# Order of the memory weights, chunk maximum in two halves and an earlier pool history load in a one-layer hybrid mixer

## The chip, the cores and the metric

One Trainium2 chip, eight cores, one program on each with its own part of the data and no exchange between them. The metric is the device time of the slowest core in microseconds, as the median over several executions.

## What is computed

One layer with three gated branches over the normalised input h. This is the reference, cut to what matters here:

```python
h = rmsnorm(x, g_pre)
proj = h @ w_in     # split: pv pz q k v o z ig fg cq cz ga gb gc
p = causal sliding means of pv over 2, 4, 8, 16 tokens, minus pv   # a sequence continues its 15 stored rows
ya = (group projection of p * silu(pz)) @ w_br_pool
# mLSTM, chunks of 128 tokens, 4 heads of 512, carry (C, n, m) from chunk to chunk
m = max(b + m0, max over s of dlog); w = exp(b[-1] - b + ig - m_new); decay = exp(b[-1] + m0 - m_new)
C_new = decay * C0 + sum(w * v k^T)
yb = (sigmoid(o) * mlstm(q, k, v, ig, fg) * silu(z)) @ w_br_mlstm
mk, mv = split(rmsnorm(mem, g_mem) @ w_mem_kv)      # 256 memory tokens
yc = (cross_attn(cq, mk, mv) * silu(cz)) @ w_br_mem
y = x + rmsnorm((sigmoid(ga)*ya + sigmoid(gb)*yb + sigmoid(gc)*yc) @ w_out, g_post)
```

Each core has 1,024 prompt rows and 128 rows of 16 sampled sequences (nine tiles of 128 rows), besides 1,024 earlier rows of its prompt (for the state that its half starts from), 256 memory rows, and the matrix memories (64 blocks of 1 MB) and cached keys and values of its 16 sequences.

## The kernel before

`schedule()` writes out one list of steps by hand. Every engine (TensorE, ScalarE, VectorE, GpSimd, SyncE) walks the same list and issues its own part of each step, waiting on semaphores for the others. So a step's place in the list sets its place on each engine's queue, and an engine that waits holds back all its later steps.

The order is: statistics, normalisation and transposes of the rows, among them the cross-attention queries (`cq`); then eight blocks, fb 0 to 7, each with `kt` (one 128-column piece of memory keys), `cz` (a gate piece, three groups of 384 rows, with one `norm` and one or more `gate` steps between them); `vm` (memory values, 512 columns at once, two groups) stands behind block 3 and block 7. Then `qx`, `chain 0` and `hp0`, and the four heads: keys `k`, `kp` and `vp` on the earlier rows, values, queries, `fa` and `fn`, `o`, `z`, and with head 3's z also the pool branch (`pv`, `pz`, `pl`, `grp`). At the end come the branch projections and the output projection.

`group(g, *sides)` in `schedule()` adds a matmul group and the side steps hung on it by `at(n, ...)`. Side steps are the softmax and attention over the memory (`sc`, `nrm`, `at`, `av`) and `chain 1` to `chain 4`, the gate arithmetic of the mLSTM. In `chain 3` VectorE (L1103 to L1145) runs 33 instructions of 4 elements per partition, each waiting for the one before it, for the running maximum over 16 chunks, then the weights `wall`, `dall`, `thr`, whose exponentials ScalarE takes in the same step (L900 to L906), and the scaled weights `wscb`. Jobs with due times (the sampled sequences: `kvl`, `sK`, `sV`, `cast`, `unit`, `preA` to `preC`, `post`) are put in as the groups go by.

Weights go through eight places of 128 columns each in `s_W` (1 MB of float32 in DRAM for a place, cast to bfloat16 by the transfer). `wkeys` is the order in which they are loaded; places are dealt round, a piece takes one and a block of four (`vm`, `k`, `v`, `o`, `z`, `out`) takes four. GpSimd issues a load (`w_load`, L1516) once the last group that used any of its places has ended, in the order of `wkeys` and on one queue. Before, `kt0 cz0 kt1 cz1 kt2 cz2 kt3 cz3` take places 0 to 7, `vm0` 0 to 3, `kt4 cz4 kt5 cz5` 4 to 7, `kt6 cz6 kt7 cz7` 0 to 3, `vm1` 4 to 7, and the first key block `k0` again 0 to 3, `v0` 4 to 7.

The pool branch of VectorE starts with a copy out of `hist` (the 15 stored rows, L1176). GpSimd loads `wpg` and then `hist` at step `pv 0 0` (L1570 to L1574); `hist` overlays a buffer of head 2's sampled rows, free after `post 2`.

Of the kernel before, what the change touches and what calls it, by code (L numbers as in the profile page):

```python
# [9 lines left out]
ALU = mybir.AluOpType  # L10
# [20 lines left out]
def schedule():  # L31
# [4 lines left out]
    s += [("stats", 9), ("norm", 8), ("cq", 5, 0), ("cq", 5, 1), ("stats", 10), ("norm", 9)]  # L36
    s += [("cq", fb, 2) for fb in range(4)] + [("stats", 11), ("norm", 10), ("cq", 4, 2), ("cq", 5, 2), ("stats", 12)]
    s += [("cq", fb, tg) for fb in (6, 7) for tg in range(3)]
    for fb in range(8):
        s += [("kt", fb), ("cz", fb, 0), ("norm", 11 + fb), ("cz", fb, 1)]  # L40
        if fb < 6:
            s.append(("stats", 13 + fb))
        s += [("gate", fb), ("cz", fb, 2)]
        if fb in (3, 7):
            s += [("vm", fb // 4, 0), ("vm", fb // 4, 1)]
        else:
            s += [("gate", 8 + n) for n in ((0, 1), (2, 3), (4, 5), (), (6,), (7,), (8,))[fb]]
    s += [("qx",), ("chain", 0), ("hp0",)]

    jobs = [(2.0, None, [("kvl", n) for n in range(4)])]  # L50
    for p in range(8):
# [29 lines left out]
    def at(n, *steps):  # L81
        side.setdefault(n, []).extend(steps)

    at(0, ("chain", 1)); at(2, ("chain", 2)); at(4, ("chain", 3)); at(12, ("chain", 4))
    for i in range(8):
        at(2 * i, ("sc", i)); at(2 * i + 1, ("nrm", i)); at(2 * i + 2, ("at", i)); at(2 * i + 3, ("av", i))
    for h in range(4):
# [47 lines left out]
    for i in range(NT):  # L135
        s.append(("out", 3, i))
        if i < 4:
            s.append(("out", 2, i + 5))
    return s


def kv_after(p):
# [25 lines left out]
def build():  # L168
# [27 lines left out]
    with ExitStack() as es:  # L196
# [52 lines left out]
        qx = at_("qx", 83968, [128, 8, 16, 32], BF16)  # L249
# [73 lines left out]
        def full(key):  # L323
            return s_full[use[key][0]], use[key][1]
# [13 lines left out]


        wkeys = [("cq", i) for i in range(8)]  # L340
        for i in range(8):
            wkeys += [("kt", i), ("cz", i)] + [("vm", i // 4)] * (i in (3, 7))
        for h in range(4):
            wkeys += [("k", h), ("v", h)] + [("q", h, dc) for dc in range(4)] + [("o", h), ("z", h)]
        for n in range(5):
# [104 lines left out]
        with nc.Block() as block:  # L450
# [379 lines left out]
            def _(act):  # L830
# [17 lines left out]
                for step in steps:  # L848
# [42 lines left out]
                    elif kind == "chain" and step[1] == 0:  # L891
# [5 lines left out]
                        act.activation(out=t1[:], in_=t1[:], func=AF.Exp, scale=-1.0).then_inc(s_g, 1)  # L897
                        act.wait_ge(s_g, 2)
                        act.activation(out=t1[:], in_=t1[:], func=AF.Ln, bias=1.0).then_inc(s_g, 1)
                    elif kind == "chain" and step[1] == 3:  # L900
                        act.wait_ge(s_g, 9)
                        act.activation(out=wall[:], in_=wall[:], func=AF.Exp).then_inc(s_g, 1)
                        act.wait_ge(s_g, 11)
                        act.activation(out=dall[:, 0:NCH, :], in_=dall[:, 0:NCH, :], func=AF.Exp).then_inc(s_g, 1)
                        act.wait_ge(s_g, 14)
                        act.activation(out=thr[:], in_=thr[:], func=AF.Exp, scale=-1.0).then_inc(s_g, 1)  # L906
                    elif kind == "sc" or kind == "sx":
                        i = step[1] if kind == "sc" else 8
# [150 lines left out]
            def _(dve):  # L1059
# [19 lines left out]
                ig = G[:, :, 0:4]  # L1079
                fg = G[:, :, 4:8]  # L1080

                def chain(k):
                    if k == 0:
                        dve.wait_ge(s_g, 3)
# [18 lines left out]
                    elif k == 3:  # L1103
# [3 lines left out]
                        dve.memset(m0[:], 0.0).then_inc(s_m0, 1)  # L1107
                        dve.wait_ge(s_m0, 1)
                        dve.wait_ge(*drained(("aT2",)))
                        n = 1  # L1110
                        for ch in range(16):
                            dve.tensor_tensor(out=Mp[:, ch, :], in0=amaxbc[:, ch, :], in1=m0[:, ch, :], op=ALU.max).then_inc(s_m0, 1)
                            n += 1
                            dve.wait_ge(s_m0, n)
                            nx = ch + 1 if ch < 15 else 17
                            dve.tensor_tensor(out=m0[:, nx, :], in0=blast[:, ch, :], in1=Mp[:, ch, :], op=ALU.add).then_inc(s_m0, 1)
                            n += 1
                            dve.wait_ge(s_m0, n)
                            if ch == 7:
                                dve.tensor_scalar(out=m0[:, 8, :], in0=m0[:, 8, :], scalar1=selc[:, 0:1], scalar2=None, op0=ALU.mult).then_inc(s_m0, 1)  # L1120
                                n += 1
                                dve.wait_ge(s_m0, n)
                        dve.wait_ge(s_m0s, 16)
                        dve.tensor_tensor(out=Mp[:, 16, :], in0=amaxbc[:, 16, :], in1=m0[:, 16, :], op=ALU.max).then_inc(s_m0, 1)
                        dve.wait_ge(s_m0, n + 1)
                        dve.tensor_tensor(out=small[:, 0:4], in0=blast[:, 16, :], in1=Mp[:, 16, :], op=ALU.add).then_inc(s_g, 1)
                        dve.tensor_tensor(out=wall[:], in0=aall[:], in1=Mp[:], op=ALU.subtract).then_inc(s_g, 1)
                        dve.wait_ge(s_g, 10)
                        dve.tensor_tensor(out=dall[:, 0:NCH, :], in0=m0[:, 0:NCH, :], in1=Mp[:], op=ALU.subtract).then_inc(s_g, 1)
                        dve.wait_ge(s_g, 12)  # L1130
                        dve.memset(dall[:, NCH, :], 1.0).then_inc(s_g, 1)
                        dve.tensor_tensor(out=thr[:], in0=ball[:], in1=Mp[:], op=ALU.add).then_inc(s_g, 1)
                        dve.wait_ge(s_g, 15)
                        dve.tensor_tensor(out=dsrc[:], in0=dall[:, 16, :].unsqueeze(1).broadcast_to([128, 16, 4]),
                                          in1=sel8.unsqueeze(2).broadcast_to([128, 16, 4]), op=ALU.mult).then_inc(s_g, 1)
# [377 lines left out]
            def _(pool):  # L1513
# [37 lines left out]
                for at, step in enumerate(steps):  # L1551
                    kind = step[0]
                    while queue and max(wstep[k] for k in wbefore[queue[0]]) <= at:
                        k = queue.pop(0)
                        behind = max(wbefore[k], key=lambda o: wstep[o])
                        pool.wait_ge(*full(wlast[behind]))
                        w_load(k)
                    if kind == "kvl":
                        n = step[1]
                        if n == 0:  # L1560
                            pool.wait_ge(s_hn, 19)
                            pool.wait_ge(s_sq, 19)
                            pool.wait_ge(s_qx, 5)
                        elif n == 8:
                            pool.wait_ge(*full(("av", 7, 1)))
                            pool.wait_ge(s_yc, 16 * 8)
                        if 4 <= n < 8 or n >= 13:
                            pool.wait_ge(*kv_free(n))
                        kv_load(n)
                    elif step == ("pv", 0, 0):  # L1570
                        pool.wait_ge(*full(("fn", 3)))
                        pool.dma_start(out=wpg[:].rearrange("p g d -> p (g d)"), in_=wpg_d).then_inc(s_wpg, 16)
                        pool.wait_ge(*full(("post", 2)))
                        pool.dma_start(out=hist[:].rearrange("p f j r -> p (f j r)"), in_=spT).then_inc(s_hist, 16)  # L1574
                    elif kind == "out" and step[1] == 3 and step[2] < 4:
                        i = step[2]
                        pool.wait_ge(s_yo[i], 16)
                        pool.dma_start(out=xr[i][0][0], in_=xm[(i + 5) * 128:(i + 6) * 128, :]).then_inc(s_xlate[i], 16)
# [3 lines left out]
            def _(sp):  # L1582
# [9 lines left out]
                for step in steps:  # L1592
# [26 lines left out]
                    elif step == ("chain", 3):  # L1619
                        sp.wait_ge(s_m0, 1)  # L1620
                        sp.dma_start(out=m0[:, 16, :], in_=bass.AP(sm.tensor, 0, [[4, 16], [0, 8], [1, 4]])).then_inc(s_m0s, 16)
                        sp.wait_ge(s_g, 8)
                        sp.dma_start(out=mp, in_=m0[0:1, 17, :]).then_inc(s_mo, 16)
                        sp.dma_start(out=ms, in_=bass.AP(small, 0, [[16 * 8, 16], [1, 4]])).then_inc(s_mo, 16)
# [193 lines left out]
```

## Time and profile before

| | us |
|---|---|
| median of 3 runs | 2343.58 |
| lowest, highest run | 2340.79, 2573.65 |
| the profiled execution, its own time | 2335.52 |
| its span on the slowest core (core 7) | 2333.6 |
| spans of the eight cores | 2303.3 to 2333.6 |

The profile is one execution, told for core 7. Its times count from the first instruction on that core. "PE" is TensorE, "DVE" VectorE, "ACT" ScalarE, "POOL" GpSimd; nearly all matmuls are issued from one helper line, L474, so groups are told apart by their tiles and shapes.

### The profile page before, as it was taken

The page shows a single profiled execution, that of the slowest core. Times are in us where ns is not written, and L with a number is a line of the kernel's source. Part 1 is how long each engine was busy: PE and PEld are TensorE (multiplying, and loading weights), DVE is VectorE, ACT ScalarE, POOL GpSimd, SP SyncE. Part 2 cuts the span into 40 slices and gives each one's busy share as a digit, 9 for nine tenths or more (in the row PEclk, how much of TensorE's full clock was granted, in tenths as well). Part 3 has the DMA queues.
Part 4 walks back from the last instruction along what each step waited for, and adds up shares of the span by engine and source line. Part 5 has one row for each costly group of instructions (what it writes and reads, how often), then busy time and mean ns, then how long its engine had stood idle before and what let it go on. Part 6 is the DMA issues. An engine that isn't in the chain of part 4 may idle for free.

```text
span 2333.6 us, 37032 instructions; the slowest of 8 cores (2303.3 to 2333.6 us)
## 1 busy us (share of the span) xinstructions
PE 2183.9 (94%) x13338; PEld 1165.9 (50%) x13338; DVE 797.6 (34%) x1575; ACT 614.9 (26%) x1004; POOL 119.7 (5%) x220
## 2 busy tenths in 40 slices
PE   4997899999999899899999978899999999999998
PEld 2664454544444444444444444456666666666543
DVE  3422422044332542324434357662222222222215
ACT  3363331143213432134331343321111111111122
POOL 1000001100000000000000000000000000000000
PEclk9998899999999999999999998999999999999999
DMA  9989658954888658883567677967434343433546
GB/s 262 223 176 183 121 112 152 148 89 135 224 219 212 143 162 228 215 216 88 196 199 211 155 181 175 252 162 203 73 64 72 65 71 66 70 67 64 132 103 234
DMA packets 84687, 357.24 MB, mean 153 GB/s; under 512 B 10258, under 2 KB 18194, under 8 KB 62866
## 3 DMA queue, kind: packets, MB, share of 16 engines
q0 software_dynamic: 39552, 139.64, 36.7%
q1 hardware_dynamic: 40066, 196.89, 25.3%
q10 hardware_dynamic: 4896, 18.35, 2.3%
q8 instruction: 114, 1.87, 0.3%
q14 instruction: 59, 0.48, 0.1%
HBM read 395.45 MB, written 95.29 MB: 210 GB/s over the span
## 4 chain that ended last, share of the span: by engine, by line
PE 80%; DMA 8%; DVE 6%; issue 3%; ACT 2%; DVEq 1%; SPq 0%; POOL 0%; ACTq 0%; POOLq 0%
PE ps L474 76%; DMA s_C0f<-sC 4%; DMA s_hist<-spT 1%; PE ps L481 1%; DVE s_sA L1192 1%; DVE s_gbc L1386 1%; DMA s_xt<-xm 1%; DVE s_C0f L1433 1%; DMA mv<-s_kvf 1%; ACT s_C0b L997 1%; PE ps L773 1%; PE ps L640 1%; ACT s_Cb L982 1%; PE ps L767 1%; DVE s_pT L1197 0%
## 5 line engine op out<-in xcount | busy, mean ns | idle before, releaser
L474 PE MATMUL ps<-s_hT,s_W 128*128 128x384 bf16 x4608 | 802.9, 331 | 12.5 <-DVE s_hT L1246 7.9
L474 PEld LDWEIGHTS ps<-s_hT,s_W 128*128 128x128 bf16 x4608 | 452.6, 99 | 321.5 <-issue 38.9
L474 PE MATMUL ps<-s_W,s_hT 128*128 128x512 bf16 x2304 | 531.1, 387 | 22.5 <-DMA s_W<-w_in 13.0
L474 PEld LDWEIGHTS ps<-s_W,s_hT 128*128 128x128 bf16 x2304 | 224.2, 99 | 298.5 <-issue 55.3
L1433 DVE SCALAR_TENSOR_TENSOR s_C0f<-s_C0f,s_dsall,ps 128x512 f32<-128x512 f32 x256 | 174.1, 742 | 229.4 <-PE ps L773 228.9
L474 PE MATMUL ps<-s_W,s_hp 128*128 128x512 bf16 x1024 | 225.6, 379 | 0.0
L839 ACT ACTIVATE s_bs<-ps 128x384 bf16<-128x384 f32 x144 | 70.7, 491 | 547.3 <-PE ps L474 547.3
L1481 DVE TENSOR_TENSOR s_bt<-ps,s_bs 128x384 f32<-128x384 f32 x96 | 53.6, 558 | 323.9 <-PE ps L474 323.9
L997 ACT CAST s_C0b<-s_C0f 128x2048 bf16<-128x2048 f32 x64 | 121.2, 1894 | 156.4 <-DMA s_C0f<-sC 151.2
L474 PEld LDWEIGHTS ps<-s_W,s_hp 128*128 128x128 bf16 x1024 | 98.5, 98 | 118.5 <-issue 4.0
L1516 POOL DMA_DIRECT2D s_W<-w_in x112 | 63.0, 565 | 1621.1 <-PE ps L474 1524.8
L474 PE MATMUL ps<-s_yTm,s_W 128*128 128x384 bf16 x768 | 132.6, 326 | 0.0
L474 PE MATMUL ps<-s_W,s_MG 128*128 128x512 bf16 x576 | 124.5, 379 | 1.8 <-DVE s_MG L1488 1.8
L1063 DVE CAST s_R<-ps 128x512 bf16<-128x512 f32 (+2 forms) x80 | 46.7, 584 | 190.4 <-PE ps L474 190.4
L474 PEld LDWEIGHTS ps<-s_yTm,s_W 128*128 128x128 bf16 x768 | 75.1, 98 | 49.7
L474 PEld LDWEIGHTS ps<-s_W,s_MG 128*128 128x128 bf16 x576 | 56.3, 98 | 69.9 <-issue 2.1
L982 ACT ACTIVATE s_Cb<-s_gbc,s_dall 128x512 bf16<-128x512 f32 x112 | 75.4, 722 | 47.8 <-DVE s_gbc L1386 47.3
L1386 DVE SCALAR_TENSOR_TENSOR s_gbc<-s_gbc,s_dall,ps 128x512 f32<-128x512 f32 x128 | 86.8, 741 | 0.0
L1475 DVE TENSOR_TENSOR s_acc<-ps,s_bs 128x384 f32<-128x384 f32 x48 | 26.8, 558 | 148.7 <-PE ps L474 145.9
L839 ACT ACTIVATE s_R<-ps 128x512 bf16<-128x512 f32 x64 | 38.0, 596 | 130.4 <-PE ps L474 130.2
L474 PE MATMUL ps<-s_yTc,s_W 128*128 128x384 bf16 x384 | 70.2, 326 | 0.0
L474 PE MATMUL ps<-s_yTp,s_W 128*128 128x384 bf16 x384 | 70.2, 326 | 0.0
(237 smaller groups left out, 1469.3 us busy)
## 6 DMA issues: line engine op xcount, KB each, us to landing
s_C0f<-sC SPq DMA_DIRECT2D x64, 1024.0 KB, 10.2
Cs<-s_C0f SPq DMA_DIRECT2D x64, 1024.0 KB, 5.9
s_W<-w_in POOLq DMA_DIRECT2D x96, 512.0 KB, 9.1
s_W<-w_in POOLq DMA_DIRECT2D x16, 2048.0 KB, 21.7
s_hp<-hps ACTq DMA_DIRECT2D x32, 512.0 KB, 7.2
s_xt<-xm SPq DMA_DIRECT2D x9, 1024.0 KB, 16.1
s_xt<-xp SPq DMA_DIRECT2D x8, 1024.0 KB, 9.8
s_KV<-ckT POOLq DMA_DIRECT2D x16, 512.0 KB, 16.0
```

What stands on the lines that cost most here:

```text
L474: ins = pe.matmul(out, lhsT=lhs[n], rhs=rhs[n], start=(n == 0), stop=(n == len(lhs) - 1))
L481: ins = pe.transpose(out=out[0:a.shape[1], c:c + a.shape[0]], in_=a, identity=ident[0:a.shape[0], 0:a.shape[0]])
L640: ins = pe.matmul(ps[bk][32 * g:32 * g + 32, hh * 256:(hh + 1) * 256], lhsT=qx[:, k, j, :], rhs=KV[kv_place(n0_ + q)[0]][:, c0:c0 + 256], ...
L839: act.activation(out=dst, in_=ps[b][:] if src is None else src, func=func, scale=scale).then_inc(s_drn[b], 1)
L982: act.activation(out=Cb[:, kc, :], in_=Cst[:, kc, :], func=AF.Copy, scale=dall[:, 9 + i, h:h + 1]).then_inc(s_cb, 1)
L997: act.copy(out=C0b[u % 2][:], in_=C0f[u % 3][:]).then_inc(s_c0b, 1)
L1063: dve.tensor_copy(out=dst, in_=ps[b][:] if src is None else src).then_inc(s_drn[b], 1)
L1386: dve.scalar_tensor_tensor(out=Cst[:, kc, :], in0=Cst[:, kc, :], scalar=dall[:, ch, h:h + 1], in1=ps[b][:], op0=ALU.mult, op1=ALU.add).the ...
L1433: dve.scalar_tensor_tensor(out=C0f[u % 3][:, g, :], in0=C0f[u % 3][:, g, :], scalar=dsall[:, 4 * g + r, h:h + 1], in1=ps[b][:], op0=ALU.mu ...
L1475: dve.tensor_tensor(out=at_acc[:], in0=ps[b][:, 0:TG], in1=bs[tg][:], op=ALU.mult).then_inc(s_drn[b], 1)
L1481: dve.tensor_tensor(out=bt2[q % 2][:], in0=ps[b][:, 0:TG], in1=bs[tg][:], op=ALU.mult).then_inc(s_drn[b], 1)
L1516: pool.dma_start(out=dst, in_=src).then_inc(s_W[wslot[k]], 16)
```

## The change

The weights of the first stage are loaded, and their steps done, in an order of their own (`first_weights()`): `kt0 kt1 cz0 kt2 cz1 kt3 cz2 kt4 vm0 kt5 cz3 kt6 cz4 vm1 kt7 cz5 cz6 cz7`. By the dealing of places `vm0`, `vm1` and `k0` now all take places 0 to 3, and `kt7 cz5 cz6 cz7` take 4 to 7, followed there by `v0`. The gate arithmetic is cut into steps 1 to 8, hung on other groups: the maximum over chunks 0 to 7 in `chain 3`, over 8 to 15 in `chain 5`, the differences in `chain 6`, all three exponentials in `chain 7`, the rest in `chain 8`. `hp0` (the first three loads of earlier rows) moves behind the fourth key group. `wpg` is loaded at step `o 3 0` and `hist` at `preC 3`.

```diff
@@ -36,16 +36,19 @@
     s += [("stats", 9), ("norm", 8), ("cq", 5, 0), ("cq", 5, 1), ("stats", 10), ("norm", 9)]
     s += [("cq", fb, 2) for fb in range(4)] + [("stats", 11), ("norm", 10), ("cq", 4, 2), ("cq", 5, 2), ("stats", 12)]
     s += [("cq", fb, tg) for fb in (6, 7) for tg in range(3)]
-    for fb in range(8):
-        s += [("kt", fb), ("cz", fb, 0), ("norm", 11 + fb), ("cz", fb, 1)]
-        if fb < 6:
-            s.append(("stats", 13 + fb))
-        s += [("gate", fb), ("cz", fb, 2)]
-        if fb in (3, 7):
-            s += [("vm", fb // 4, 0), ("vm", fb // 4, 1)]
+    for k in first_weights():
+        if k[0] == "kt":
+            s.append(k)
+        elif k[0] == "vm":
+            s += [("vm", k[1], 0), ("vm", k[1], 1)]
         else:
-            s += [("gate", 8 + n) for n in ((0, 1), (2, 3), (4, 5), (), (6,), (7,), (8,))[fb]]
-    s += [("qx",), ("chain", 0), ("hp0",)]
+            fb = k[1]
+            s += [("cz", fb, 0), ("norm", 11 + fb), ("cz", fb, 1)]
+            if fb < 6:
+                s.append(("stats", 13 + fb))
+            s += [("gate", fb), ("cz", fb, 2)]
+            s += [("gate", 8 + n) for n in ((0, 1), (2, 3), (4,), (5,), (6,), (7,), (8,), ())[fb]]
+    s += [("qx",), ("chain", 0)]
 
     jobs = [(2.0, None, [("kvl", n) for n in range(4)])]
     for p in range(8):
@@ -81,7 +84,9 @@
     def at(n, *steps):
         side.setdefault(n, []).extend(steps)
 
-    at(0, ("chain", 1)); at(2, ("chain", 2)); at(4, ("chain", 3)); at(12, ("chain", 4))
+    at(0, ("chain", 1)); at(1, ("chain", 2)); at(2, ("chain", 3)); at(3, ("hp0",)); at(12, ("chain", 4))
+    for i in range(4):
+        at(3 + i, ("chain", 5 + i))
     for i in range(8):
         at(2 * i, ("sc", i)); at(2 * i + 1, ("nrm", i)); at(2 * i + 2, ("at", i)); at(2 * i + 3, ("av", i))
     for h in range(4):
@@ -139,6 +144,12 @@
     return s
 
 
+def first_weights():
+
+    names = "kt0 kt1 cz0 kt2 cz1 kt3 cz2 kt4 vm0 kt5 cz3 kt6 cz4 vm1 kt7 cz5 cz6 cz7"
+    return [(n[:2], int(n[2])) for n in names.split()]
+
+
 def kv_after(p):
 
     if p < 2:
@@ -338,8 +349,7 @@
 
 
         wkeys = [("cq", i) for i in range(8)]
-        for i in range(8):
-            wkeys += [("kt", i), ("cz", i)] + [("vm", i // 4)] * (i in (3, 7))
+        wkeys += first_weights()
         for h in range(4):
             wkeys += [("k", h), ("v", h)] + [("q", h, dc) for dc in range(4)] + [("o", h), ("z", h)]
         for n in range(5):
@@ -897,12 +907,10 @@
                         act.activation(out=t1[:], in_=t1[:], func=AF.Exp, scale=-1.0).then_inc(s_g, 1)
                         act.wait_ge(s_g, 2)
                         act.activation(out=t1[:], in_=t1[:], func=AF.Ln, bias=1.0).then_inc(s_g, 1)
-                    elif kind == "chain" and step[1] == 3:
-                        act.wait_ge(s_g, 9)
+                    elif kind == "chain" and step[1] == 7:
+                        act.wait_ge(s_g, 11)
                         act.activation(out=wall[:], in_=wall[:], func=AF.Exp).then_inc(s_g, 1)
-                        act.wait_ge(s_g, 11)
                         act.activation(out=dall[:, 0:NCH, :], in_=dall[:, 0:NCH, :], func=AF.Exp).then_inc(s_g, 1)
-                        act.wait_ge(s_g, 14)
                         act.activation(out=thr[:], in_=thr[:], func=AF.Exp, scale=-1.0).then_inc(s_g, 1)
                     elif kind == "sc" or kind == "sx":
                         i = step[1] if kind == "sc" else 8
@@ -1079,6 +1087,22 @@
                 ig = G[:, :, 0:4]
                 fg = G[:, :, 4:8]
 
+                def chunk_max(first):
+
+                    n = 1 if first == 0 else 18
+                    for ch in range(first, first + 8):
+                        dve.tensor_tensor(out=Mp[:, ch, :], in0=amaxbc[:, ch, :], in1=m0[:, ch, :], op=ALU.max).then_inc(s_m0, 1)
+                        n += 1
+                        dve.wait_ge(s_m0, n)
+                        nx = ch + 1 if ch < 15 else 17
+                        dve.tensor_tensor(out=m0[:, nx, :], in0=blast[:, ch, :], in1=Mp[:, ch, :], op=ALU.add).then_inc(s_m0, 1)
+                        n += 1
+                        dve.wait_ge(s_m0, n)
+                        if ch == 7:
+                            dve.tensor_scalar(out=m0[:, 8, :], in0=m0[:, 8, :], scalar1=selc[:, 0:1], scalar2=None, op0=ALU.mult).then_inc(s_m0, 1)
+                            n += 1
+                            dve.wait_ge(s_m0, n)
+
                 def chain(k):
                     if k == 0:
                         dve.wait_ge(s_g, 3)
@@ -1107,29 +1131,20 @@
                         dve.memset(m0[:], 0.0).then_inc(s_m0, 1)
                         dve.wait_ge(s_m0, 1)
                         dve.wait_ge(*drained(("aT2",)))
...
+                        chunk_max(0)
+                    elif k == 5:
+                        chunk_max(8)
+                    elif k == 6:
                         dve.wait_ge(s_m0s, 16)
                         dve.tensor_tensor(out=Mp[:, 16, :], in0=amaxbc[:, 16, :], in1=m0[:, 16, :], op=ALU.max).then_inc(s_m0, 1)
-                        dve.wait_ge(s_m0, n + 1)
+                        dve.wait_ge(s_m0, 35)
                         dve.tensor_tensor(out=small[:, 0:4], in0=blast[:, 16, :], in1=Mp[:, 16, :], op=ALU.add).then_inc(s_g, 1)
                         dve.tensor_tensor(out=wall[:], in0=aall[:], in1=Mp[:], op=ALU.subtract).then_inc(s_g, 1)
-                        dve.wait_ge(s_g, 10)
                         dve.tensor_tensor(out=dall[:, 0:NCH, :], in0=m0[:, 0:NCH, :], in1=Mp[:], op=ALU.subtract).then_inc(s_g, 1)
-                        dve.wait_ge(s_g, 12)
+                        dve.tensor_tensor(out=thr[:], in0=ball[:], in1=Mp[:], op=ALU.add).then_inc(s_g, 1)
+                    elif k == 8:
+                        dve.wait_ge(s_g, 14)
                         dve.memset(dall[:, NCH, :], 1.0).then_inc(s_g, 1)
-                        dve.tensor_tensor(out=thr[:], in0=ball[:], in1=Mp[:], op=ALU.add).then_inc(s_g, 1)
                         dve.wait_ge(s_g, 15)
                         dve.tensor_tensor(out=dsrc[:], in0=dall[:, 16, :].unsqueeze(1).broadcast_to([128, 16, 4]),
                                           in1=sel8.unsqueeze(2).broadcast_to([128, 16, 4]), op=ALU.mult).then_inc(s_g, 1)
@@ -1567,9 +1582,10 @@
                         if 4 <= n < 8 or n >= 13:
                             pool.wait_ge(*kv_free(n))
                         kv_load(n)
-                    elif step == ("pv", 0, 0):
+                    elif step == ("o", 3, 0):
                         pool.wait_ge(*full(("fn", 3)))
                         pool.dma_start(out=wpg[:].rearrange("p g d -> p (g d)"), in_=wpg_d).then_inc(s_wpg, 16)
+                    elif step == ("preC", 3):
                         pool.wait_ge(*full(("post", 2)))
                         pool.dma_start(out=hist[:].rearrange("p f j r -> p (f j r)"), in_=spT).then_inc(s_hist, 16)
                     elif kind == "out" and step[1] == 3 and step[2] < 4:
@@ -1619,6 +1635,7 @@
                     elif step == ("chain", 3):
                         sp.wait_ge(s_m0, 1)
                         sp.dma_start(out=m0[:, 16, :], in_=bass.AP(sm.tensor, 0, [[4, 16], [0, 8], [1, 4]])).then_inc(s_m0s, 16)
+                    elif step == ("chain", 6):
                         sp.wait_ge(s_g, 8)
                         sp.dma_start(out=mp, in_=m0[0:1, 17, :]).then_inc(s_mo, 16)
                         sp.dma_start(out=ms, in_=bass.AP(small, 0, [[16 * 8, 16], [1, 4]])).then_inc(s_mo, 16)
```

## Rows read from the trace of the kernel before

**Rows 1.** The page's first part, busy time of the engines
```profile
PE 2183.9 (94%) x13338; PEld 1165.9 (50%) x13338; DVE 797.6 (34%) x1575; ACT 614.9 (26%) x1004; POOL 119.7 (5%) x220
```

**Rows 2.** TensorE's waits: us in total, times, longest
```profile
PE ps L767 <- ACT s_C0b L997: 30.9, 9, 6.3
...
PE ps L474 <- DMA s_W<-w_in: 13.0, 1, 13.0
PE ps L474 <- DVE s_rr_ L1367: 8.5, 1, 8.5
PE ps L474 <- ACT s_aTt L834: 8.2, 1, 8.2
...
PE ps L640 <- ACT s_ea L923: 2.9, 1, 2.9
```

**Rows 3.** TensorE's timeline: start, us, what, idle before
```profile
112.98 1.91 PE L474 MATMUL ps<-s_memhT,s_W 128*128 128x256 bf16 x16
...
158.75 7.07 PE L474 MATMUL ps<-s_W,s_memhT 128*128 128x512 bf16 x32
...
210.23 7.07 PE L474 MATMUL ps<-s_W,s_memhT 128*128 128x512 bf16 x32
230.31 5.04 PE L474 MATMUL ps<-s_W,s_hT 128*128 128x512 bf16 x16 [13.01 <-DMA s_W<-w_in]
...
266.86 1.86 PE L474 MATMUL ps<-s_aTt,s_Vp 128*128 128x128 bf16 x16 [8.23 <-ACT s_aTt L834]
...
273.41 5.68 PE L474 MATMUL ps<-s_W,s_hT 128*128 128x512 bf16 x16
```

**Rows 4.** GpSimd's timeline, weight loads: start, us, what
```profile
136.19 0.75 POOL L1516 DMA_DIRECT2D s_W<-w_kv  x1 [21.98 <-PE ps L474]
...
167.92 0.56 POOL L1516 DMA_DIRECT2D s_W<-w_in  x1
...
210.95 0.75 POOL L1516 DMA_DIRECT2D s_W<-w_in  x1 [21.39 <-PE ps L474]
```

**Rows 5.** The first two of these loads in short windows: KB in SBUF, us to landing
```profile
s_W<-w_kv POOLq DMA_DIRECT2D x1, 2048.0 KB, 21.7
...
s_W<-w_in POOLq DMA_DIRECT2D x1, 512.0 KB, 21.6
```

**Rows 6.** Windows: stretch, its us, engines' busy us, clock, DMA share, GB/s
```profile
124.00:128.00 4.00, 4.00 (x58) 3.17 (x55) 2.62 (x5) 2.80 (x4) 0.00 (x0) 1.00 0.02 5
...
136.00:210.00 74.00, 74.00 (x704) 50.60 (x701) 21.71 (x39) 38.93 (x57) 5.73 (x10) 1.00 0.98 190
```

**Rows 7.** TensorE's waits on core 5, 0 to 350 us
```profile
PE ps L474 <- DMA s_W<-w_kv: 0.6, 1, 0.6
```

**Rows 8.** TensorE's timeline around a short wait
```profile
1248.13 7.97 PE L474 MATMUL ps<-s_hT,s_W 128*128 128x384 bf16 x48
...
1262.60 10.35 PE L474 MATMUL ps<-s_hT,s_W 128*128 128x384 bf16 x48
```

**Rows 9.** VectorE's timeline in chain 3, first and late
```profile
254.44 0.16 DVE L1112 TENSOR_TENSOR s_Mp<-s_amaxbc,s_m 128x4 f32<-128x4 f32 x1 [0.17 <-DVE s_m L1107]
...
263.04 0.16 DVE L1116 TENSOR_TENSOR s_m<-s_blast,s_Mp 128x4 f32<-128x4 f32 x1
...
268.71 1.29 DVE L1075 TENSOR_REDUCE s_mx<-ps 128x2 f32<-128x512 f32 x2
```

**Rows 10.** The chain that ended last, one piece: start, us, what
```profile
1366.51 31.50 DMA s_hist<-spT
```

**Rows 11.** VectorE's timeline, first pool step
```profile
1398.11 0.24 DVE L1176 COPY s_ux<-s_hist 128x240 bf16<-128x240 bf16 x1 [13.63 <-DMA s_hist<-spT]
```

**Rows 12.** TensorE's timeline behind it
```profile
1400.75 0.58 PE L474 MATMUL ps<-s_R,s_kT 128*128 128x128 bf16 x4 [8.50 <-DVE s_rr_ L1367]
...
1402.74 5.05 PE L474 MATMUL ps<-s_hT,s_W 128*128 128x384 bf16 x16
```

**Rows 13.** Windows, as in rows 6
```profile
1320.00:1340.00 20.00, 19.35 (x111) 9.05 (x110) 7.17 (x21) 8.61 (x13) 0.00 (x0) 0.95 0.36 74
```

More of the change, by code:

```diff
@@ L1109, in chain @@
                         dve.wait_ge(*drained(("aT2",)))
[L1110 to L1122, printed above, removed]
+                        chunk_max(0)
+                    elif k == 5:
+                        chunk_max(8)
+                    elif k == 6:
                         dve.wait_ge(s_m0s, 16)
                         dve.tensor_tensor(out=Mp[:, 16, :], in0=amaxbc[:, 16, :], in1=m0[:, 16, :], op=ALU.max).then_inc(s_m0, 1)
-                        dve.wait_ge(s_m0, n + 1)
+                        dve.wait_ge(s_m0, 35)
                         dve.tensor_tensor(out=small[:, 0:4], in0=blast[:, 16, :], in1=Mp[:, 16, :], op=ALU.add).then_inc(s_g, 1)
                         dve.tensor_tensor(out=wall[:], in0=aall[:], in1=Mp[:], op=ALU.subtract).then_inc(s_g, 1)
-                        dve.wait_ge(s_g, 10)
                         dve.tensor_tensor(out=dall[:, 0:NCH, :], in0=m0[:, 0:NCH, :], in1=Mp[:], op=ALU.subtract).then_inc(s_g, 1)
-                        dve.wait_ge(s_g, 12)
+                        dve.tensor_tensor(out=thr[:], in0=ball[:], in1=Mp[:], op=ALU.add).then_inc(s_g, 1)
+                    elif k == 8:
+                        dve.wait_ge(s_g, 14)
                         dve.memset(dall[:, NCH, :], 1.0).then_inc(s_g, 1)
-                        dve.tensor_tensor(out=thr[:], in0=ball[:], in1=Mp[:], op=ALU.add).then_inc(s_g, 1)
                         dve.wait_ge(s_g, 15)
```

## The prediction

> **What bounds the kernel now.** I read the page's busy times first: TensorE is busy for 94% of the span [rows 1], so only its remaining 150 us, and the matmuls that run slowly after a wait, can be won. The list of TensorE's waits says where they lie [rows 2]. Three parts belong to this change: 13.0 us for a block of weights, 8.2 + 2.9 us for ScalarE's `aTt` and `ea`, and 8.5 us for VectorE's `rr_`. The largest entry, 30.9 us in 9 waits for state blocks (`C0b`), is not touched. TensorE's timeline places them [rows 3]: the weights are those of `k0` (start 230.31), the ScalarE wait ends at 266.86, and groups right behind a wait are slow: 5.04 and 5.68 us, where two groups of the same shape take 7.07 us, so 3.5 each.
>
> Two per cent of 2343.6 us, 47 us, is about what a measurement of this kernel can tell from no change.
>
> **Part 1: the key block.** GpSimd issued `k0` at 210.95 [rows 4], when TensorE was done with the fourth and last piece in places 0 to 3, and 6.4 us before it was done with everything (217.3); the load takes until 230.31. In the new order `k0` takes the places of `vm1` and so is issued when `vm1` has been used, with kt7, cz5, cz6, cz7 still to compute. From the timeline, four blocks kt + cz take 158.75 − 112.98 = 45.8 us [rows 3], some 1.75 of each the kt, so a cz block is some 9.7 us. The cover is 1.75 + 3 × 9.7 = 31 us against the 19.4 us that the load took. Its wait of 13.0 us goes, and the slow first group's 1.5 us with it: −14.4 us.
>
> **What that brings: later memory weights.** All loads are on one queue, and from 136 to 210 us the transfer engines are busy for 0.98 of the time [rows 6]. So the same bytes in another order make something else late. Rate: `vm0` landed at 136.19 + 21.7 = 157.9, the eighth single piece behind it (cz7) at 167.92 + 21.6 = 189.5 [rows 4, 5]: 31.6/8 = 3.95 us for a place. Now by hand. Cz0 starts at 116.5, kt2 ends at 128.1, and `vm0` (4 places) is issued then, 8 us earlier than before, into a time when the engines are nearly idle (0.02 from 124 to 128 [rows 6]). TensorE wants it after cz1, kt3, cz2, kt4, at 151.0: 22.9 us later, against 21.7 measured. One more row load of 1 MB falls in that time, at up to 4 us, so it lands at 150 to 154: 1.5 us late. Behind it on the queue are kt5, cz3, kt6, cz4 (wanted at 158, 160, 169 and 171) and then `vm1`, eight places, 8 × 3.95 = 31.6 us after `vm0`: 184 to 188. TensorE wants `vm1` at 180.4, or 182 with the first delay. I take 5 us for both waits together. Core 5 already waited 0.6 us for a memory block in the old order [rows 7], so this limit is near. After it kt7, cz5 to cz7 land one each 4 us, each before its turn, and `k0` some 16 us after cz7, about 219 against a need at 222.
>
> A wait also slows the matmuls behind it: after a wait of 5 us, 48 of them took 10.35 us where 48 had taken 7.97 [rows 8], 2.4 us. I add 3 us: **+8 us** (bounds 0, all in time, and +17, twice the waits plus the slow groups).
>
> A sentence from the Trainium skill would make this term nothing: "DMA: Bandwidth & Descriptors", Bandwidth, has about 2 us and then the bytes at 436 GB/s for one core alone and about 358 GB/s a core with both cores of a memory streaming; by an estimate from the latter a block of 4 MB takes 13.7 us and twelve places from 128.1 end at 165, well before 180.4, and the sum would be 8 us better. Here the block took 21.7 us [rows 5].
>
> `v0` is issued only at 222 to 227 (before at 218) and takes its places alone, so it lands by 247, as before; it is first used some 50 us behind the start of the keys. The four cached-key blocks behind it need one place time each, so the second lands at 250 to 256, and `sK 0` wants it at about 257: 0, at most +4.
>
> **Part 2: the chunk maximum.** In `chain 3` VectorE runs the 33 small instructions from 254.44 to 263.2, and gets to the next softmax maximum only at 268.71, 14.3 us later [rows 9]. ScalarE stood in the same step for `wall`, with the attention copy `aTt` queued behind it, and TensorE behind that. The waits of 8.2 and 2.9 us and the slow work behind them (1.86 for 1.06, 5.68 for 3.5, and the like at `sK`) make 14.8 us. Halved, VectorE does 4.6 us, then `sc 1`'s maximum (1.4), then 4.3 us, then the normalisation; the 3.5 us of `chain 8` run while a key group runs. ScalarE gets its exponentials behind both, with its inputs ready. By the bank ring of six, the group `k 0 4` needs a bank of `sc 1`: free at 4.6 + 0.6 + 1.4 + 1.0 = 7.6 to 7.9 us after `chain 3`'s transpose, wanted at 5.9. That is 2.0 us, and the later steps fit to within 0.3. So 14.8 becomes 2.3: **−12.5 us** (bounds −4, should both halves still stand together in front of TensorE, and −14.8). `chain 0` now comes straight before a key group that doesn't wait; TensorE has that group of 3.5 us to do while ScalarE and VectorE take about as long, so 0 to 0.5. `hp0`'s issues on ScalarE, 1.5 us, go behind `k 0 3`, at a time when the first `kp` is still six groups away; its transfers push the cached keys by less than 4 us, the bound above.
>
> **Part 3: the history.** The load was issued at 1366.51 behind four weight pieces and `wpg` and took 31.5 us [rows 10]. VectorE waited 13.63 us for it [rows 11], holding the mLSTM's `rr_` behind it; TensorE waited 8.5, then 0.9, and had a slow group (5.05 for 2.6) [rows 12]. In the new kernel the load is issued at about 1317, when the transfers are 0.36 busy [rows 13], and is there long before. VectorE's two steps, 2.1 us from 1398.11 to the first `rr_` at 1400.2, go to 1384.5; `rr_` is then bound by its matmul at 1389.5. 1400.2 − 1389.5 = **−11 us** (bounds −6, when the state blocks become what is late, and −13.6, the whole wait). `wpg` goes behind the block of z weights at 1280, and the state block loaded then isn't needed until 1335: nothing.
>
> The sum: −14.4 + 8 − 12.5 − 11 = −30 us. Against the profiled execution: 2335.5 − 30 = 2305.5. That execution was 8.1 us under the median of the runs, 2343.6, so the forecast for the median is 2313.6, a ratio of 0.987.
>
> **The rivals.**
> Weights in time (20%): `vm0` starts on idle engines and the queue keeps a rate of 3.6 or less; the +8 goes, gain 38, 2305.6. For it: the 0.02. Against: 0.98 behind it, and core 5. By the rate that the Trainium skill states, as above, it would come out so.
> Weights pay back all of it (14%): the waits for the two memory blocks take 15 us; gain 23, 2320.6. For it: rows 7, and that the wait removed only measures one end of a full queue.
> The history's gain is eaten by the state blocks (10%): loads of 1 MB, each wanted as the pool groups get shorter, are what TensorE waits for behind 1437; should those not move earlier with the units, only 0 to 3 of the 11 us stay; gain 20, 2323. Against: each load is issued at the end of an earlier unit, so they move together.
> Halves no better (7%): VectorE's order is the same amount of work with only one maximum between; gain 22, 2322.
> Slower (4%): the weight queue, with the row loads and the stores now in the way of all of it, falls behind for good. Twenty places lie from `vm0` to `k0`, so `k0` lands at 128 + 2 + 20R; it begins to cost more than all parts bring when it is over 25 us behind 230.3, at R = 6.3 us for a place. At 7 us it is 270, 40 late: 15 us slower, 2358. Against it is the 3.95.
> The forecast itself has 45%.
>
> The range: 2300 is weights in time and the whole history wait; 2330 is waits of 17 us with 4 us for cached keys and 6 instead of 11. For over 2% faster, 47 us would be needed, more than all three parts without any new wait (40): 4%. Over 2% slower needs R near 8: 2%. The rest, 94%, is within 2%.
>
> **What would show it.** TensorE's waits: no entry of 13 us for `w_in` in front of the first key group, but one or two for `w_kv` with 3 to 8 us in all; `vm0`'s first group near 151 to 154 and `vm1`'s near 184 to 188; the first key group at 222 to 228; the first `sK` near 257. VectorE's chunk maximum in two runs of 16 with one maximum between. No wait for `hist`, its load under 20 us. The forecast is wrong if the `w_kv` waits are over 15 us, if the wait for `aTt` comes back at over 5 us, or if waits for `C0b` behind 1400 grow by about what the history gives.

## The result and the profile after

| | before | after |
|---|---|---|
| median, us | 2342.18 (4 runs) | 2313.18 (4 runs, 2309.52 to 2315.84) |
| span of the slowest core in the profiled execution | 2333.6 | 2307.8 |
| mean span of the eight cores | 2323.1 | 2301.7 |

The ratio is 0.9888, with a 95% interval of 0.9874 to 0.9901: 26 us less, 1.1%. The forecast was 2313.6 us, from 30 us less. Some executions of every kernel run some per cent longer, at a lower granted clock on some cores: the ratios leave them out (so 26 us stands beside medians that are 29 apart), and where only the profile of such an execution is at hand, below for `hist` alone and the quarters, nothing but two short stretches is read from it.

The slowest core is now core 1 (before, core 7). TensorE's waits there, in us in total, times and longest:

```profile
PE ps L777 <- ACT s_C0b L1005: 32.9, 7, 6.6
...
PE ps L491 <- DVE s_ea L1299: 4.8, 1, 4.8
...
PE ps L484 <- DMA s_W<-w_kv: 1.8, 2, 1.6
...
PE ps L484 <- DMA s_W<-w_in: 1.7, 1, 1.7
...
PE ps L575 <- DVE s_lf L1109: 0.7, 1, 0.7
```

Against [rows 2], the 13.0, 8.5, 8.2 and 2.9 us are gone. In their place stand 3.5 us for weights, 4.8 for `ea` and 0.7 for `lf`, with another 0.9 behind it. The waits for state blocks (`C0b`) are where they were: 32.9 us on this core, 30.9 on core 7 before. Now TensorE's timeline on core 1 (start, us, instruction, idle before it):

```profile
152.85 7.07 PE L484 MATMUL ps<-s_W,s_memhT 128*128 128x512 bf16 x32 [0.23 <-DMA s_W<-w_kv]
...
163.38 2.76 PE L484 MATMUL ps<-s_hT,s_W 128*128 128x384 bf16 x16 [1.71 <-DMA s_W<-w_in]
...
185.85 7.07 PE L484 MATMUL ps<-s_W,s_memhT 128*128 128x512 bf16 x32 [1.59 <-DMA s_W<-w_kv]
...
222.98 3.62 PE L484 MATMUL ps<-s_W,s_hT 128*128 128x512 bf16 x16
227.32 0.41 PE L575 MATMUL ps<-s_lf,s_call 128*128 128x64 f32 x2 [0.72 <-DVE s_lf L1109]
...
229.23 1.03 PE L484 MATMUL ps<-s_KTp,s_cqT 128*128 128x256 bf16 x8 [0.89 <-issue]
...
251.30 1.01 PE L491 MATMUL ps<-s_identb,s_ea 128*128 128x128 bf16 x8 [4.84 <-DVE s_ea L1299]
252.10 1.91 PE L484 MATMUL ps<-s_KTp,s_cqT 128*128 128x256 bf16 x8
253.81 4.50 PE L484 MATMUL ps<-s_W,s_hT 128*128 128x512 bf16 x16
...
260.12 3.63 PE L484 MATMUL ps<-s_W,s_hT 128*128 128x512 bf16 x16
```

On this core the two memory blocks start at 152.9 and 185.9, in the stretches that the prediction gave (151 to 154 and 184 to 188). The group behind a wait of 1.6 or 1.7 us takes its usual 7.07 or 2.76 us. The first key group starts with no wait, at 222.98; on core 7, where it started at 230.31 [rows 3], it is now at 219.32. Over the eight cores it starts at 216.8 to 223.9, on five of them ahead of the 222 to 228 that had been given. Behind the 4.84 us wait three pieces are slow, 1.01, 1.91 and 4.50 for 0.61, 1.04 and 3.62.

The history, on core 7, the core of [rows 10 to 12] (its issue to landing, then VectorE's first pool step):

```profile
s_hist<-spT POOLq DMA_DIRECT2D x1, 480.0 KB, 18.3
```
```profile
1348.78 0.25 DVE L1191 COPY s_ux<-s_hist 128x240 bf16<-128x240 bf16 x1
```

18.3 us instead of 31.5. The load was issued at 1280.11, so it had landed some 50 us before the copy, which has no wait of its own.

Single cores scatter by 10 us and more in the long stretch of state blocks, so the parts are read from the starts of four groups in TensorE's timeline: the first key group (A), the key group behind the first `sK` (B), the first pool group (C) and the first branch group (D). Each number is the mean of the eight cores ("the mean core" from here on) in one profiled execution of the kernel. From D to the output projection it is 623.35 us in every kernel of this study.

```
us, mean of 8 cores     A        A to B    B to C     C to D
before                228.95     44.91    1083.00    206.97
after                 220.74     37.73    1084.27    199.12
difference             -8.2      -7.2       +1.3       -7.9
forecast               -5        -13.9       0        -11
```

### The profile page after: what moved, and what is told of

Same layout as the page of the kernel before. It is cut to its first block, busy times and chain, and to the rows that moved or that the text cites. A ratio compares the mean times of both kernels' runs of the same rounds, so it can differ in the third digit from the quotient of the medians.

```text
span 2307.8 us, 37029 instructions; the slowest of 8 cores (2291.2 to 2307.8 us)
## 1 busy us (share of the span) xinstructions
PE 2177.2 (94%) x13338; PEld 1162.5 (50%) x13338; DVE 797.5 (35%) x1575; ACT 613.9 (27%) x1004; POOL 119.7 (5%) x220
## 4 chain that ended last, share of the span: by engine, by line
PE 80%; DMA 7%; DVE 5%; issue 4%; ACT 3%; DVEq 1%; SPq 0%; ACTq 0%; POOLq 0%
PE ps L484 76%; DMA s_C0f<-sC 4%; PE ps L491 1%; DMA s_W<-w_kv 1%; DMA s_xt<-xm 1%; DVE s_gbc L1401 1%; DVE s_sA L1207 1%; DVE s_C0f L1448 1%; ACT s_C0b L1005 1%; PE ps L783 1%; ACT s_Cb L990 1%; PE ps L650 1%; PE ps L777 1%; DMA Cs<-s_C0f 1%; ACT s_sqj L865 0%
## 5 line engine op out<-in xcount | busy, mean ns | idle before, releaser
L484 PE MATMUL ps<-s_W,s_hT 128*128 128x512 bf16 x2304 | 525.3, 384 | 9.3 <-DVE s_by L1394 6.4
```

The lines of the kernel that those rows point to most:

```text
L484: ins = pe.matmul(out, lhsT=lhs[n], rhs=rhs[n], start=(n == 0), stop=(n == len(lhs) - 1))
```

## The experiments

**Each part alone, on the kernel before.** The first takes `first_weights()` into `schedule()` and `wkeys` and nothing else:

```diff
-        for i in range(8):
-            wkeys += [("kt", i), ("cz", i)] + [("vm", i // 4)] * (i in (3, 7))
+        wkeys += first_weights()
```

> The kernel before with the new order of the memory weights alone. Theory (the load for the first key block is off the path, memory blocks are late by little): no wait of 13 us before the first key group, which starts 7 to 9 us earlier (219 to 223 on the cores), w_kv and w_in waits of 1 to 5 us in all, the 8.2 and 2.9 us waits in chain 3 unchanged; sixth key group's successor (the group behind the first sK) 8 to 12 us earlier, time 2330 to 2336, 8 to 12 us less than before. Rival (given back: v0 and the cached keys come as much later as the keys came earlier, and TensorE waits for them at sK): less than 4 us gained at that group and in the time.

Measured: a ratio to the kernel before of 0.9902 (0.9871 to 0.9933). A is at 222.32, 6.6 us earlier, and A to B 43.91, 1.0 less; C to D 206.73. In A to B the first group is no longer slow, but `chain 0` is now late: the waits of 0.72 us for `lf` and 0.88 behind it stand here on every core, as in the changed kernel, and in none of the cores of the next run, which keeps the old order. The 8.2 and 2.9 us of `chain 3` stand as before. TensorE waits 3.7 us for weights on the mean core, where it was 11.6. So B comes 7.6 us earlier (expected 8 to 12, and 7 to 9 for A), well over the rival's 4: the order's gain is not given back at `sK`.

The second has the change's gate steps, with the code behind them, and the move of `hp0`:

```diff
-    at(0, ("chain", 1)); at(2, ("chain", 2)); at(4, ("chain", 3)); at(12, ("chain", 4))
+    at(0, ("chain", 1)); at(1, ("chain", 2)); at(2, ("chain", 3)); at(3, ("hp0",)); at(12, ("chain", 4))
+    for i in range(4):
+        at(3 + i, ("chain", 5 + i))
```

> The kernel before with the gate arithmetic cut in steps 1 to 8, the halves, and hp0 moved; weights and history as before. Theory (the wait for aTt came from VectorE's 14.3 us in one step): the 13 us wait for k0 stays, the waits of 8.2 and 2.9 us become one of 4 to 5 us for ea, the group behind the first sK starts 6 to 8 us earlier; time 6 to 8 us less. Rival (ScalarE is held by the stores of mv, which land at 241, and not by the arithmetic): the gate steps now come earlier than these stores have landed, a wait for ea of 8 us or more stands at the first attention transpose, and 0 to 3 us are gained.

Measured: 0.9941 (0.9905 to 0.9977). A 228.38, as before; A to B 36.96, 8.0 us less. The wait for `ea` is 4.8 us on every core, though the stores of `mv` are where they were. The theory holds.

The third has the two loads moved:

```diff
-                    elif step == ("pv", 0, 0):
+                    elif step == ("o", 3, 0):
...
+                    elif step == ("preC", 3):
                         pool.wait_ge(*full(("post", 2)))
...
```

> The kernel before with wpg loaded at step o 3 0 and hist at preC 3, nothing else. Theory (the wait for hist is on the path and what follows moves with it): no VectorE wait for hist, no TensorE wait for rr_; from the first pool group to the first branch group 8 us less on the mean core, 11 on the cores that waited 13 us; time 8 to 11 us less. Rival (the state blocks are what is late behind it): TensorE's waits for C0b grow by 6 us or more on every core, and the time is 0 to 4 us less.

Measured: 0.9966 (0.9917 to 1.0015), which alone tells nothing. The stretches do: C to D is 199.20, 7.8 us less, A to B is 45.18, unchanged. VectorE's wait for `hist` was 5 to 16 us over the cores and kernels that had it, 10.6 on the mean core before; it is gone. TensorE's waits for `C0b` within C to D are 10.4 us on the mean core, for 9.2 before and 9.4 in the changed kernel; with the order alone, where the history is as late as before, they are 9.9. So at most some 1 us goes there, which the scatter covers, and not 6 or more.

**Is the history late by its place on the queue?** Two kernels, again made from the kernel before: `hist` issued ahead of `wpg` in the same step, and `hist` at `preC 3` with `wpg` left where it was.

```diff
                     elif step == ("pv", 0, 0):
+                        pool.wait_ge(*full(("post", 2)))
+                        pool.dma_start(out=hist[:].rearrange("p f j r -> p (f j r)"), in_=spT).then_inc(s_hist, 16)
...
-                        pool.wait_ge(*full(("post", 2)))
-                        pool.dma_start(out=hist[:].rearrange("p f j r -> p (f j r)"), in_=spT).then_inc(s_hist, 16)
```

> The kernel before with hist issued ahead of wpg, both still at step pv 0 0. Theory (the 31.5 us are the four weight pieces and wpg in front of hist on one queue, some 4 us for each megabyte): hist lands 4 to 5 us sooner after the first pool group, VectorE's wait for it falls from 10.6 us on the mean core to 6 to 7, and the stretch from the first pool group to the first branch group from 207 to 203 to 204.5 us. Rival (the transfer is late because of the state blocks, not its place on the queue): wait and stretch as before.

C to D 202.26, 4.7 us less; VectorE's wait 7.1 us on the mean core, for 10.6. The wait is just over the range and the stretch just under it. Swapping two loads thus brings over half of the part's gain.

```diff
                     elif step == ("pv", 0, 0):
...
+                    elif step == ("preC", 3):
                         pool.wait_ge(*full(("post", 2)))
...
```

> The kernel before with hist at preC 3 and wpg left at pv 0 0. Theory (hist alone was on the path, wpg is first used some 60 us later): no wait for hist and the stretch at 199 to 200 us, as with both moved. Rival (taking wpg out of the way of the state blocks is part of the gain): 201 to 204 us.

C to D 198.94, and no wait for `hist`. So moving `wpg` as well brings nothing more (199.20 with both). Both theories hold: the place behind `wpg` is worth 4.7 us, and the rest comes with the earlier issue. In the changed kernel `hist` still stands behind four weight pieces, but lands in 18.3 us.

**What sets the rate of the weights.** In the changed kernel, the stores of the earlier rows and their loads are cut to an eighth, so that this kernel leaves out seven eighths of their values:

```diff
-                        act.dma_start(out=hp[n % 3][:], in_=hps[n % 8]).then_inc(s_hl[n % 3], 16)
+                        act.dma_start(out=hp[n % 3][0:16, :], in_=hps[n % 8][0:16, :]).then_inc(s_hl[n % 3], 16)
...
-                        sp.dma_start(out=hps[t - 11], in_=hp[(t - 11) % 3][:]).then_inc(s_hps[(t - 11) % 3], 16)
+                        sp.dma_start(out=hps[t - 11][0:16, :], in_=hp[(t - 11) % 3][0:16, :]).then_inc(s_hps[(t - 11) % 3], 16)
```

> The changed kernel with the stores of the transposed earlier rows (hps, eight of 512 KB between 120 and 225 us) and their later loads cut to the first 16 of 128 partitions; the remaining partitions of the loaded tiles keep older rows, so the state and outputs that rest on the earlier rows are of other data. Theory (the weight queue's rate in the memory stage is what the transfer engines leave it, 3.95 us for a place, and the waits for w_kv and w_in follow from it): with 0.45 MB less to move per block, places land faster, 3.4 to 3.7 us each, and the waits for w_kv and w_in before the first key group fall from 3 to 4 us to under 1.5 us on the mean core. Rival (the queue is limited by itself, at a fixed rate for a casting load): waits and rate are the same as before.

The waits for weights before A are 0.95 us on the mean core, for 2.6 in the changed kernel, and A is 1.8 us earlier, 218.93. `vm1` on core 1, from issue to landing, in the changed kernel and in this one:

```profile
s_W<-w_kv POOLq DMA_DIRECT2D x1, 2048.0 KB, 25.1
```
```profile
s_W<-w_kv POOLq DMA_DIRECT2D x1, 2048.0 KB, 21.3
```

Over the eight cores `vm1` took 24.0 us and now takes 21.0; `vm0` was not faster (21.5 and 22.1). From the landing of `vm0` to that of `vm1`, eight places, it was 32.9 us and is 29.9, so 4.1 and 3.7 us for a place, where 3.4 to 3.7 had been expected. Bytes of another queue thus set a good part of this wait, and the weight queue isn't held at a rate of its own. By the Trainium skill ("DMA: Bandwidth & Descriptors", Queues, rings and completion order) an engine goes round the queues that have work for it, packet by packet. The trace agrees as far as it shows this: with fewer bytes on the other queue the block took 3.8 us less on core 1.

**The wait for `ea`.** VectorE's timeline in the changed kernel, core 1:

```profile
238.01 0.16 DVE L1094 TENSOR_TENSOR s_Mp<-s_amaxbc,s_m 128x4 f32<-128x4 f32 x1 [0.25 <-DVE s_m L1131]
...
242.68 1.29 DVE L1083 TENSOR_REDUCE s_mx<-ps 128x2 f32<-128x512 f32 x2 [0.17 <-DVE s_m L1102]
...
244.15 0.15 DVE L1094 TENSOR_TENSOR s_Mp<-s_amaxbc,s_m 128x4 f32<-128x4 f32 x1
...
248.14 0.16 DVE L1098 TENSOR_TENSOR s_m<-s_blast,s_Mp 128x4 f32<-128x4 f32 x1
248.69 1.29 DVE L1311 TENSOR_TENSOR s_yTa<-ps,s_yTa 128x512 bf16<-128x512 f32 x2 [0.38 <-DVE s_m L1098]
249.89 0.17 DVE L1295 RECIPROCAL s_mx<-s_mx 128x4 f32<-128x4 f32 x1
250.17 0.87 DVE L1299 TENSOR_SCALAR s_ea<-s_ea,s_mx 128x256 bf16<-128x256 bf16 x4
```

First half, one maximum, second half, then the product of `av 0`, and only then the normalisation on which TensorE's transpose waits. Four kernels, all made from the changed one, take this apart. The first puts `nrm` in front of `av`:

```diff
-        at(2 * i, ("sc", i)); at(2 * i + 1, ("nrm", i)); at(2 * i + 2, ("at", i)); at(2 * i + 3, ("av", i))
+        at(2 * i + 1, ("nrm", i))
+    for i in range(8):
+        at(2 * i, ("sc", i)); at(2 * i + 2, ("at", i)); at(2 * i + 3, ("av", i))
```

> The changed kernel with VectorE's normalisation of tile i (nrm) put before the product of tile i-1 (av) in the same side step. Theory (TensorE's 4.8 us wait at the second attention transpose is VectorE's queue: second half of the maximum, then av's product of 1.3 us, then nrm): the wait is 3.5 to 3.7 us, 1.2 to 1.3 shorter, on every core, and the time the same within its interval. Rival (a bank of the ring holds TensorE there): the wait stays at 4.8.

The wait is 3.5 us on every core: the theory. A to B is 35.72, 2.0 us less, as the slow pieces behind it shrink too, from 1.9 us on the mean core to 1.2; on three cores nothing is slow behind the 3.5 us.

The second has the second half and what follows two groups later:

```diff
-        at(3 + i, ("chain", 5 + i))
+        at(5 + i, ("chain", 5 + i))
```

> The changed kernel with chain 5, 6, 7 and 8 two groups later (at side steps 5 to 8 instead of 3 to 6). Theory (the wait of 4.8 us at the second attention transpose is the second half standing in VectorE's queue in front of nrm 1): it is 0 to 0.5 us, the stretch from the first key group to the one behind the first sK takes 31 to 33 us on the mean core (37.7 in the changed kernel), 5 to 6.5 us less, and the time is 5 us less at most. Rival (any eight steps of the maximum between two attention steps cost a wait): the wait stands at the next transpose instead, and the stretch is 36 us or more.

```profile
246.90 0.61 PE L491 MATMUL ps<-s_identb,s_ea 128*128 128x128 bf16 x8 [1.33 <-DVE s_ea L1299]
```

A to B is 32.37, 5.4 us less, in the range; the wait is 1.3 us, not 0 to 0.5, and no transpose behind it is slow. So the second half was 3.5 us of the wait of 4.8, and the 1.3 that are left are what `av 0` took in the first of these kernels; the first half still stands in front of `nrm 1` too. Time 2305.14, ratio to the kernel before 0.9788 (0.9723 to 0.9852).

The third keeps that later place of steps 5 to 8 and has the maximum in four parts, with two more steps, 9 and 10, for the second and third:

```diff
+    at(3, ("chain", 9)); at(4, ("chain", 10))
     for i in range(4):
-        at(3 + i, ("chain", 5 + i))
+        at(5 + i, ("chain", 5 + i))
...
-                    n = 1 if first == 0 else 18
-                    for ch in range(first, first + 8):
+                    n = 1 + 2 * first + (first >= 8)
+                    for ch in range(first, first + 4):
...
```

> The changed kernel with the maximum in four parts of four chunks, at side steps 2, 3, 4 and 5, and chain 6, 7 and 8 at 6, 7 and 8. Theory: no wait for ea at all, the stretch from the first key group to the one behind the first sK 31 to 32.5 us. Rival (VectorE's total work in these steps is the limit, however cut): 34 us or more.

A to B 31.63, in the range; a wait for `ea` of 0.6 us is left on every core, where none had been expected. Against the kernel with two later halves the quarters bring 0.7 us; the later place had brought 5.4. The ratio is 0.9815 (0.9707 to 0.9923).

The fourth hangs every step of the gate arithmetic but `chain 4` one group later (the diff is against the third):

```diff
-    at(0, ("chain", 1)); at(1, ("chain", 2)); at(2, ("chain", 3)); at(3, ("hp0",)); at(12, ("chain", 4))
-    at(3, ("chain", 9)); at(4, ("chain", 10))
+    at(1, ("chain", 1)); at(2, ("chain", 2)); at(3, ("chain", 3)); at(3, ("hp0",)); at(12, ("chain", 4))
+    at(4, ("chain", 9)); at(5, ("chain", 10))
     for i in range(4):
-        at(5 + i, ("chain", 5 + i))
+        at(6 + i, ("chain", 5 + i))
```

> The kernel with quarters, and every step of the gate arithmetic one group later (chain 1 behind the second key group). Theory (the 0.7 us wait for lf and the 0.9 us behind it come from chain 0, for which one key group of 3.5 us is too little cover): no wait for lf, the stretch 29.5 to 31 us, 1.5 us less than with quarters alone. Together against the changed kernel: 7 to 8 us less up to that group, a time of 2303 to 2309. Rival (the later end of the arithmetic is waited for by the first scaled values, wsc, or at chain 4): a wait of 2 us or more for s_wsc or s_dsrc, and no gain over quarters.

A to B 29.50 on every core, no wait for `lf` and none of the rival's; a wait for `ea` of 1.3 us is back. The time is 2301.61 us (2297.09 to 2305.53), the lowest median of the study; ratio to the kernel before 0.9773 (0.9708 to 0.9837). The mean span is 2289.8 us, 12 less than that of the changed kernel, of which 8.2 are A to B; most of the rest is B to C (1080.36 for 1084.27), where nothing was changed.

Last, the fourth with the first's edit, `nrm` ahead of `av`:

> The shifted quarters with nrm of tile i before av's product of tile i-1. Theory (the 1.3 us wait for ea that is left is av's product in front of nrm): the wait is 0 to 0.2 us, the stretch from the first key group to the one behind the first sK 28 to 28.7 us, 1 us less; the time 2299 to 2308, not to be told from the shifted quarters. Rival (it is chunk arithmetic still): the stretch stays at 29.5.

A to B is 28.67, 0.8 us less, and the wait for `nrm` is gone; 0.4 us for ScalarE's `ea` is left, a little over the 0 to 0.2 expected. The ratio, 0.9839 (0.9769 to 0.9908), doesn't tell it from the kernel with the shift alone.

The kernel before ran at medians of 2353 to 2360 us beside these, so ratios of different experiments are not set against each other here. The stretches A to B and C to D are.

## Why the prediction was right, and where not

The time and the sign came out. The sum did so with terms that were off in both directions.

**The key block (−14.4).** Right: issued behind `vm1` at 193.5 on core 1, `k0` had 29.5 us of cover and no wait. As a term for all cores the wait was taken a little large, as core 7 waited 13.0 us and the mean core 11.6; the slow group behind it, taken at 1.5 us, was 2.3 on the mean core.

**Later memory weights (+8).** The mechanism and its places were right: `vm0`, then `cz3`, then `vm1`, started on core 1 when the hand sum said, at some 4 us for a place. The size was 5 for waits and 3 for slow matmuls; it measured 2.6 for waits on the mean core (3.5 on core 1). Behind them matmuls ran slowly on one core of eight only, core 6, where a group took 4.30 us for 2.76 behind a wait of 2.52. The price of the slow matmuls had been taken from a wait of 5.3 us. The 13.7 us for a block that the prediction estimates from the Trainium skill ("DMA: Bandwidth & Descriptors", Bandwidth; the 2 us of it stand in the page's section Anatomy of one DMA) did not come: the two blocks took 18.9 to 25.6 us over the cores, and the measurement decides.

**The chunk maximum (−12.5).** This is the step that failed. The prediction put the new cost at 2.3 us: a ring bank for `k 0 4`, "and the later steps fit to within 0.3". It measured 4.84 us for the second attention transpose, on every core, and 1.9 on the mean core for slow pieces behind it (2.15 on core 1): 6.8 us. So some 8 us were gained, as in the run with this part alone (8.0). The bank wait did not come at all: in the list `at 0` stands before `sc 1`, so six banks back from `k 0 4` is the one of `at 0`. What came was a wait for VectorE's normalisation: the prediction has the second half in front of it but no price for that, and it does not name the product of `av 0`, which stands before `nrm 1` in the list. Moving the second half away took 3.5 us off the wait, putting `nrm` first took 1.3, together all of it.

**`chain 0` (0 to 0.5).** It cost 2.4 us on the mean core: 0.72 and 0.88 of waits on every core, and 1.7 of slow matmuls behind them on four of the eight. It comes with the new order, which took away the 13 us under which `chain 0` had been hidden; one more group of cover removed it.

These two terms make 9.2 us where 2.3 to 2.8 had been forecast, and A to B missed its forecast by 6.7.

**The history (−11).** The mechanism was right, and the state blocks took back next to nothing (9.4 us of waits for `C0b` in C to D, for 9.2). The size was taken from core 7, where VectorE waited 13.63 us; over the cores it was 7.6 to 13.7 and TensorE's wait 2.4 to 8.6. Before, C to D was 209.1 us on the mean of the four cores that waited 12.3 us or more, and 204.8 on the four others; now it is 199.1 on the mean of all. The mean gain is 7.9.

Against the forecast the mean core gained 3.2 us more up to A, and 6.7 less from A to B, 1.3 less from B to C and 3.1 less from C to D: 22.0 of 30 us.

The slowest core, from which the time is taken, gained 25.8, and part of that is luck. From core 7 before to core 1 after, A to B is 6.0 us less, C to D 7.0 less, and B to C, where nothing was changed, 5.2 less (1092.67 and 1087.43), though the mean core is 1.3 slower there. Luck too is that 2313.6 and 2313.18 lie so close: the sum was added to a median that held one execution of 2573.65 us, 8.1 us over the profiled one. Against the profiled execution the forecast was 2305.5, and it came out at 2309.5.

**The rivals.** Weights in time came near: only 2.6 of the 8 us were there, and 1 is left with lighter stores. Payback in full, the history eaten, and a slower kernel are ruled out by the runs with one part each. "Halves no better" was the one to weigh more: the halves did bring some 8 us, but leave nearly as much, which the kernels with other places of the same steps then won.

## What to carry to other kernels

Where side work is hung on a written order of steps, write down each engine's own queue for the steps in question, in the order of the list, before saying what fits: here a product left out, and a half maximum without a price, hid a wait of 5 us. For a chain of tiny dependent instructions, look first for the place, then for the size of the pieces: two halves at neighbouring groups left a wait of 4.8 us, the same halves with the second moved two groups further 1.3, and quarters, moved likewise, 0.6. When a wait goes, ask what was hidden under it: here `chain 0`, 2.4 us. On a busy transfer queue a load's place counts: one load up brought over half of what issuing it early did.

## What was not expected of the hardware

How long TensorE had waited did not settle whether the matmuls behind it ran slowly. In the changed kernel the two short waits at `lf`, 0.72 and 0.88 us, are the same on every core. Behind them the key group took its 3.6 us on four cores and up to 5.25 on the others, with the piece before it slow on some. First core 2, then core 3:

```profile
226.35 5.25 PE L484 MATMUL ps<-s_W,s_hT 128*128 128x512 bf16 x16
```
```profile
230.44 3.62 PE L484 MATMUL ps<-s_W,s_hT 128*128 128x512 bf16 x16
```

The granted clock from 226.4 to 231.4 on core 2 is 0.68, so the clock was at the lower of its two levels, 1.2 for 2.4 GHz, for a part of that time; on core 1, where this group is fast, it is 1.00 from 230.1 to 233.5. Behind the wait of 3.5 us in the run with `nrm` first, three cores had nothing slow and one had 3.0 us. The wait of 4.84 us was followed by slow pieces on all eight cores, 1.6 to 2.2 us. What decides the case between is open.

Single cores differ by up to 23 us in the stretch from B to C, with the same instructions. Their waits for state blocks go with it. Before, core 3 took 1069.4 us with 7.5 us of waits for `C0b` in this stretch, core 4 1092.3 with 23.5; in the changed kernel core 7 took 1073.2 with 9.2, core 3 1090.5 with 22.7, and the other cores follow in nearly the same order. The waits are some 14 to 16 us of each difference. Why a core falls behind its state blocks there, and another doesn't, was not settled.
